# A mixture of experts: outputs stored as rows and gathered by tokens, weights in 2 MB transfers

### What does this kernel compute?

```python
def swiglu(h, w1, w3, w2):
    return (jax.nn.silu(h @ w1) * (h @ w3)) @ w2

def moe(h, router_w, router_b, w1, w3, w2):
    ...
    logits = (t @ router_w).astype(jnp.float32) + router_b.astype(jnp.float32)
    top_v, top_i = lax.top_k(logits, TOP_K)          # 2 of 8
    wts = jax.nn.softmax(top_v, axis=-1)
    gates = jnp.sum(jax.nn.one_hot(top_i, N_EXPERTS, dtype=jnp.float32) * wts[..., None], axis=1).astype(t.dtype)
    out = gates[:, 0:1] * swiglu(t, w1[0], w3[0], w2[0])
    for e in range(1, N_EXPERTS):
        out = out + gates[:, e:e + 1] * swiglu(t, w1[e], w3[e], w2[e])
    ...
# in trunk: w1, w3 are 1024 x 3584 and w2 is 3584 x 1024 for each expert
        x = x + g2 * ff
    return rmsnorm(x, final_g), kvs
```

### Which lines change?

An expert's `y_slot` is no longer spread by TensorE: it is stored into a DRAM tensor `y_rows`, four transfers for each expert, issued by SyncE during the next expert's loads. At the end each token fetches its two rows with indirect transfers on GpSimd, scales them by its gates, and the residual and the last norm are done on token rows. For this, TensorE turns `xT` and lays out the gate modulation as rows during the third expert. The rows of later rounds are cleared to zero once, early. The experts' weights come in transfers of 2 MB (two pieces each), into a ring of six pairs: three in `raw`, three in `raw_2`, which takes over the place of the dense layers' rounded copies.

```diff
-    rnd = sb("rnd", [P, 4 * KT * T], F32R)
-    w_lo = sb("w_lo", [P, STAGE, HALF], F32R)
-    with nc.sbuf_tensor("w_hi", [P, STAGE, HALF], F32R) as w_hi:
-        pass
+    with ExitStack() as rounded:
+        rnd = rounded.enter_context(nc.sbuf_tensor("rnd", [P, 4 * KT * T], F32R))
+        w_lo = rounded.enter_context(nc.sbuf_tensor("w_lo", [P, STAGE, HALF], F32R))
+        w_hi = rounded.enter_context(nc.sbuf_tensor("w_hi", [P, STAGE, HALF], F32R))
+    raw_2 = sb("raw_2", [P, RAW, HALF])
...
+    def pair_slot(t):
+
+        k = t % PAIR_SLOTS
+        if k < PAIR_SLOTS // 2:
+            at = (2, 0, 4)[k]
+            return raw_2[:, at:at + PAIR, :]
+        at = (4, 0, 2)[k - PAIR_SLOTS // 2]
+        return raw[:, at:at + PAIR, :]
...
-        def spread(given, y_ready_at):
-
-            pe.wait_ge(give_copied, given)
-            pe.wait_ge(y_out, y_ready_at)
-            for i in range(2):
-                for g in range(GROUPS):
-                    for j in range(STRIPS):
...
+        def side_rows(n):
...
+                if n < 4:
+                    last = pe.transpose(b[:, i * P:(i + 1) * P], xT[:, c, g * P:(g + 1) * P], ident)
+                else:
+                    last = mm(b[:, i * P:(i + 1) * P], mods[:, 1, 40 + c, g:g + 1].to_broadcast([P, P]), ident, True, True)
+            last.then_inc(aux_full, 1)
...
-                pe.wait_ge(raw_full[m % RAW], 16 * (m // RAW + 1) + 16 * (MOE_PIECES // RAW) * job)
-                return raw[:, m % RAW, :].rearrange("p (i n) -> p i n", i=2)
+                t = MOE_LOADS * job + i // PAIR
+                pe.wait_ge(moe_full[t % PAIR_SLOTS], 16 * (t // PAIR_SLOTS + 1))
+                return pair_slot(t)[:, i % PAIR, :].rearrange("p (i n) -> p i n", i=2)
...
-                    for g in range(GROUPS):
-                        for t in range(NG):
-                            c = g * T + t * P
-                            last = pe.transpose(ps[:, 6 + c // 512, c % 512:c % 512 + P],
-                                                give[:, t, g * P:(g + 1) * P], ident)
-                    last.then_inc(give_full, 1)
...
+            if n == LAST_DOWN + RAW + 1:
+                sp.wait_ge(*used_up[SPLIT.index(LAST_DOWN)])
+                sp.dma_start(pair_slot(0), moe_stream[0, 0]).then_inc(moe_full[0], 16)
+
+        def store_rows(job):
+
+            sp.wait_ge(y_out, job + 1)
+            at = job % EXPERTS * OWN_ROWS + job // EXPERTS * SLOTS
+            for j in range(STRIPS):
+                out = y_rows[at:at + SLOTS, j * QUARTER:(j + 1) * QUARTER].rearrange("(g m) n -> m g n", g=GROUPS)
+                sp.dma_start(out, y_slot[STRIP * j:STRIP * (j + 1)]).then_inc(y_stored, 16)
 
         def load_expert(job, e):
-            for i in range(MOE_PIECES):
...
-                sp.dma_start(raw[:, slot, :], moe_stream[i, e]).then_inc(raw_full[slot], 16)
+            for i in range(0 if job else 1, MOE_LOADS):
+                t = MOE_LOADS * job + i
...
+                sp.wait_ge(e_used, PAIR * (t + 1))
+                sp.dma_start(pair_slot(t), moe_stream[i, e]).then_inc(moe_full[t % PAIR_SLOTS], 16)
+                if e and i == PAIR_SLOTS:
+                    store_rows(job - 1)
...
+        pool.memset(tok[:], 0.0).then_inc(zeros_ready, 1)
+        pool.wait_ge(zeros_ready, 1)
+        for e in range(EXPERTS):
+            later = y_rows[e * OWN_ROWS + SLOTS:(e + 1) * OWN_ROWS, :].rearrange("(r p) d -> p r d", p=SLOTS)
+            pool.dma_start(later, tok[0:SLOTS]).then_inc(rows_clear, 16)
...
+        pool.wait_ge(rows_ready, 1)
+        for g in range(NG):
+            for c in range(2):
+                pool.indirect_dma_start(taken[:, g, c, :], None, y_rows,
+                                        bass.IndirectOffsetOnAxis(ap=row_idx[:, 2 * g + c:2 * g + c + 1], axis=0),
+                                        ).then_inc(got[g][c], 16)
...
+        dve.wait_ge(y_stored, 16 * STRIPS * EXPERTS)
+        dve.tensor_copy(row_idx[:], row_f.rearrange("p g c -> p (g c)")).then_inc(rows_ready, 1)
+        for g in range(NG):
+            dve.wait_ge(first_scaled, g + 1)
+            dve.wait_ge(got[g][1], 16)
+            sum_ = taken[:, g, 1, :]
+            link(dve.scalar_tensor_tensor(sum_, sum_, gate_2[:, g:g + 1], taken[:, g, 0, :], ALU.mult, ALU.add))
+            link(dve.tensor_tensor(sum_, sum_, gate_row[:, g, :], ALU.mult))
+            dve.tensor_tensor(x_tok[:, g, :], x_tok[:, g, :], sum_, ALU.add).then_inc(x_final, 1)
...
+            dve.scalar_tensor_tensor(tok[:, g, :], x_tok[:, g, :], rstd[:, g:g + 1], final_row, ALU.mult,
+                                     ALU.mult).then_inc(y_done, 1)
...
-    moe = np.empty((MOE_PIECES, EXPERTS, P, HALF), np.float32)
+    moe = np.empty((MOE_LOADS, EXPERTS, P, PAIR, 2, HALF // 2), np.float32)
```

More of the change, by code:

```diff
@@ L53 @@
 QUARTER = D // STRIPS
+PAIR = 2
+PAIR_SLOTS = 6
+RING = PAIR * PAIR_SLOTS
+MOE_LOADS = MOE_PIECES // PAIR
+OWN_ROWS = ROUNDS * SLOTS
 CONSTS = [("ident", P), ("ones", P), ("earlier", P), ("slot_ids", SLOTS), ("expert_ids", EXPERTS)]
@@ L160 @@
 N_SPLIT = len(SPLIT)
-assert MOE_PIECES % RAW == 0 and len(MOE_PLAN) == MOE_PIECES
+LAST_DOWN = max(n for n, piece in enumerate(PLAN) if piece[0] == "w2")
+assert MOE_PIECES % PAIR == 0 and len(MOE_PLAN) == MOE_PIECES
 ROWS = 4
@@ L194, in _build @@
     router_bias = sb("router_bias", [P, EXPERTS])
-    small = sb("small", [P, 176])
+    small = sb("small", [P, 192])
+    row_idx = sb("row_idx", [P, 2 * NG], U32)
+    y_rows = nc.dram_tensor("y_rows", (EXPERTS * OWN_ROWS, D), F32).ap()
     idx = sb("idx", [P, NG, 8], U32)
@@ L239, in _build @@
     take = region(BATCHES, NG, BATCH * SLOTS)
-    give = region(NG, GROUPS * P)
-    giveT = region(GROUPS, T)
-    acc = region(KT, T)
+    gate_row = region(NG, D)
+    final_row = region(D)
     moe_silu, moe_g = region(GROUPS, QUARTER), region(GROUPS, QUARTER)
@@ L245, in _build @@
     y_slot = region(GROUPS, QUARTER)
+    x_tok = hT[:].rearrange("p k t -> p (k t)").rearrange("p (g d) -> p g d", g=NG)
+    taken = raw[:, 0:NG, :].rearrange("p g (c d) -> p g c d", c=2)
     free[0] = 0
@@ L280, in _build @@
     chosen = small[:, 112:128].rearrange("p (g e) -> p g e", g=NG)
-    gates = small[:, 128:144].rearrange("p (g e) -> p g e", g=NG)
+    place = small[:, 128:144].rearrange("p (g e) -> p g e", g=NG)
     rank = small[:, 144:160].rearrange("p (g e) -> p g e", g=NG)
@@ L284, in _build @@
     most_f = small[:, 168:169]
+    row_f = small[:, 172:176].rearrange("p (g c) -> p g c", g=NG)
+    sq_sum = small[:, 176:178]
     ps = ctx.enter_context(nc.psum_tensor("ps", [P, 8, 512], F32))
     raw_full = [sem(f"raw_full{i}") for i in range(RAW)]
+    moe_full = [sem(f"moe_full{i}") for i in range(PAIR_SLOTS)]
     hi_done, lo_done = sem("hi_done"), sem("lo_done")
@@ L327, in _build @@
     y_out = sem("y_out")
[L328 to L331, removed]
-    out_kv, out_y = sem("out_kv"), sem("out_y")
-    CREDIT = RAW
+    y_stored = sem("y_stored")
+    aux_full, aux_copied = sem("aux_full"), sem("aux_copied")
+    in_final = sem("in_final")
+    zeros_ready, rows_clear = sem("zeros_ready"), sem("rows_clear")
+    rows_ready = sem("rows_ready")
+    got = [[sem(f"got{g}{c}") for c in range(2)] for g in range(NG)]
+    first_scaled = sem("first_scaled")
+    x_final, ssq_ready = sem("x_final"), sem("ssq_ready")
+    y_done = sem("y_done")
+    out_kv, out_y = sem("out_kv"), sem("out_y")
+    CREDIT = RING
+    def pair_slot(t):
[5 more added lines that the diff above has]
+        return raw[:, at:at + PAIR, :]
     def wide(b, rows):
@@ L753, in gather, with expert @@
             last.then_inc(hg_full, 1)
-        def spread(given, y_ready_at):
-            pe.wait_ge(give_copied, given)
-            pe.wait_ge(y_out, y_ready_at)
-            for i in range(2):
-                for g in range(GROUPS):
-                    for j in range(STRIPS):
[L762 to L768, removed]
+        def side_rows(n):
+            b = ps[:, 6 + n % 2, :]
+            if n == 0:
+                pe.wait_ge(hg_even, KT)
+                pe.wait_ge(hg_odd, KT)
+                pe.wait_ge(mods_done, 2 * 12)
+            elif n > 1:
+                pe.wait_ge(aux_copied, n - 1)
+            g, half = n // 2 % 2, n % 2
+            for i in range(4):
+                c = 4 * half + i
+                if n < 4:
[3 more added lines that the diff above has]
+            last.then_inc(aux_full, 1)
+        def expert(job, batch, e):
             at = [0]
@@ L805, in expert @@
                 up(0, q)
[L806 to L809, removed]
             for s in range(1, MOE_SLICES):
@@ L812, in expert @@
                     pe.wait_ge(e_g, MOE_SLICES * job + s - 1)
-                if s == 3 and spreads:
-                    pe.wait_ge(acc_added, 4 * (job + extra) + 4)
                 for q in range(4):
@@ L818, in expert @@
                         gather(batch + 1, 4 * (s - 3) + q, e // BATCH + 1)
```

(171 more changed lines are left out.)

5 lines of the change are left out of this document (removed).

### What did one profiled run look like?

The page is one execution under the profiler, slowest core; times in us unless marked ns, Lnnn a source line. Parts: engine busy times, 40 slices in busy tenths (PEclk is TensorE's granted clock), DMA queues, the critical chain, the costliest instruction groups (busy, mean ns, idle before and its releaser), DMA issues.

```text
span 1435.2 us, 44256 instructions
## 1 busy us (share of the span) xinstructions
PE 1383.2 (96%) x21168; PEld 990.8 (69%) x21168; DVE 370.5 (26%) x641; ACT 245.4 (17%) x340; POOL 11.4 (1%) x21
## 2 busy tenths in 40 slices
PE   5799999999989999999999999999999999999997
PEld 4789999999869766665566666666666666666665
DVE  1658554555343310111010111011012011111013
ACT  1534442333231300000000000000000000000002
POOL 0000000000000000000000000000000000000000
PEclk9899999999989699999999999999999999999998
DMA  9757578555437399998899999999999999999990
GB/s 353 305 204 294 221 292 334 215 179 191 157 119 294 118 358 405 404 379 317 348 367 391 408 378 395 413 395 366 412 393 385 404 405 366 407 407 371 398 403 34
DMA packets 65041, 465.84 MB, mean 325 GB/s; under 512 B 7332, under 2 KB 7624, under 8 KB 8920
## 3 DMA queue, kind: packets, MB, share of 16 engines
q1 hardware_dynamic: 64184, 460.69, 81.6%
q0 software_dynamic: 672, 2.27, 0.6%
HBM read 461.35 MB, written 1.57 MB: 323 GB/s over the span
## 4 chain that ended last, share of the span: by engine, by line
PE 92%; DMA 4%; ACT 2%; DVE 2%; issue 0%; SPq 0%; DVEq 0%; POOL 0%
PE ps L423 91%; DMA raw<-dense_stream 4%; ACT hT L976 1%; DVE w_lo L1095 1%; ACT w_hi L950 1%; PE ps L502 0%; PE ps L835 0%; PE ps L566 0%; DVE xT L1322 0%; ACT rnd L981 0%; SPq L875 0%; DVE xT L1404 0%; DVE hT L1184 0%; DVE arena L1389 0%; DVE ada_rows L1140 0%
## 5 line engine op out<-in xcount | busy, mean ns | idle before, releaser
L423 PE MATMUL ps<-raw,hg 128*32 128x256 f32 x10752 | 587.5, 379 | 0.0
L423 PEld LDWEIGHTS ps<-raw,hg 128*32 128x32 f32 x10752 | 347.9, 110 | 234.8 <-issue 6.7
L423 PE MATMUL ps<-rnd,w_hi 128*128 128x256 f32 x1632 | 303.2, 288 | 12.9 <-DVE rnd L1189 9.7
L423 PE MATMUL ps<-raw,arena 128*32 128x256 f32 x5376 | 296.2, 379 | 0.0
L423 PEld LDWEIGHTS ps<-rnd,w_hi 128*128 128x128 f32 x1632 | 258.1, 195 | 18.7 <-issue 11.0
L423 PEld LDWEIGHTS ps<-raw,arena 128*32 128x32 f32 x5376 | 173.8, 110 | 115.7 <-issue 1.9
L423 PE MATMUL ps<-rnd,w_lo 128*128 128x256 f32 x816 | 233.1, 286 | 0.0
L1419 DVE TENSOR_TENSOR arena<-ps,arena 64x768 f32<-64x768 f32 x48 | 46.1, 960 | 542.6 <-ACT arena L1047 542.5
L1047 ACT ACTIVATE arena<-ps 64x768 f32<-64x768 f32 x56 | 44.9, 802 | 698.7 <-PE ps L423 698.7
L423 PEld LDWEIGHTS ps<-rnd,w_lo 128*128 128x128 f32 x816 | 159.0, 195 | 0.0
L1095 DVE TENSOR_TENSOR w_lo<-raw,w_hi 128x2048 fp32r<-128x2048 f32 x53 | 121.3, 2291 | 132.4 <-ACT w_hi L950 132.4
(11 more groups left out here) (118 smaller groups left out, 388.5 us busy)
## 6 DMA issues: line engine op xcount, KB each, us to landing
raw<-moe_stream SPq DMA_DIRECT2D x336, 1024.0 KB, 7.0
raw<-dense_stream SPq DMA_DIRECT2D x101, 1024.0 KB, 7.6
out<-tok SPq DMA_DIRECT2D x4, 256.0 KB, 2.0
arena<-dft_constants POOLq DMA_DIRECT2D x1, 640.0 KB, 8.8
tok<-in_x_prompt SPq DMA_DIRECT2D x1, 512.0 KB, 6.4
tok<-in_x_sample SPq DMA_DIRECT2D x1, 512.0 KB, 7.8
arena<-bias_table POOLq DMA_DIRECT2D x1, 512.0 KB, 6.2
out<-arena POOLq DMA_DIRECT2D x2, 256.0 KB, 4.3
```

The costliest lines, as they stand in the source:

```text
L423: return pe.matmul(out, lhsT, rhs, start=first, stop=last, **kw)
```

### How fast was the old version?

| | before |
|---|---|
| median of 3 runs | 1435.12 us |
| profiled execution: time | 1437.01 us |
| profiled execution: span | 1435.2 us |
| PE busy | 1383.2 us (96%) |
| DVE busy | 370.5 us (26%) |
| ACT busy | 245.4 us (17%) |
| HBM read and written | 461.35 MB, 1.57 MB |

### What was predicted before the run?

The prediction took TensorE to set the expert stage's time, with transfers keeping ahead. About 20 us saved there, 3 us added at the end and nothing for the clearing gave 1418 us, 17 us faster, range 1409 to 1429.

### What happened to the run time?

Faster: a run takes 0.76% less time than it did.

The changed kernel takes 1427.2 us, the median of five runs (1424.55 to 1429.16), against 1438.05 us for the kernel before (five runs, 1435.04 to 1439.97). The ratio is 0.9924, with a 95% interval of 0.9905 to 0.9943: 10.9 us faster. The forecast was 1418 us, 17 us faster, with a range of 1409 to 1429.

A forecast was written before the change was run, and what follows sets the result against it.

The forecast's parts named there:

- 27 us leaving TensorE: Expert stage: seven spreads, 20.1 us, and the give matrices' transposes, 7.0 us, leave TensorE's path.
- 7.3 us of new products coming onto it: Third expert: 16 added transposes, about 2.3 us, and 16 broadcast products, put at 5 us, on TensorE.
- 20 us net: Expert stage: it ends about 20 us sooner after removed and added TensorE work are set against each other.
- the larger transfers and the deeper ring remove no wait: Expert weights: 2 MB transfers and the deeper ring remove no existing wait; they only hold the pace as demand rises.
- the transfers keep ahead although their share reads 9 tenths: Expert weights: a piece lands 7.0 us after issue, under three pieces' worth of PE work with a ring of seven.
- where transfers have room; I give it nothing: Dense layers, near 85 us: clearing 6.3 MB of rows was taken to cost no time.
- Forecast 3 us longer: Tail after the last weight piece: 22.4 us before, about 25 us after the change, with copies and waits.
- 2.5 were forecast: Tail: the store of the last expert's rows to DRAM takes about 2.5 us.
- instead of 9: Tail: four indirect gathers of 512 KB in a row on GpSimd take 9 us for all.
- the last group's 3.4: Tail: VectorE's sums for the last token group take about 3.4 us.
- the forecast's allowance for copies and waits: Tail: an unitemised part for copies and waits, included in the total of about 25 us.
- 0 - 20 + 3: Whole kernel: nothing for the clearing before the experts, about 20 us less in the expert stage, 3 us more at the end.

### Why was the prediction right in its direction and short of its size?

**The main cause.** The kernel became faster because 27 us of products and transposes left TensorE, which sets the pace of the experts. From the first expert product to the last copy of an expert's rows it took 911.6 us before and 891.3 after. With the same number and shapes of products and transposes put back, into banks that nothing reads, that stretch took 919.4 us, 28.1 more, and the whole kernel 1453.02 us. The prediction had 27 us leaving TensorE and 7.3 us of new products coming onto it, 20 us net. This step held: the new products measured 4.6 + 2.6 = 7.2 us, and the stretch became 20.3 us shorter.

**The transfers.** The prediction said that the larger transfers and the deeper ring remove no wait, and that the transfers keep ahead although their share reads 9 tenths. Both were measured: with the 2 MB transfers and the deeper ring alone, and the expert outputs still spread by TensorE, the kernel took 1438.5 us, 1.0003 of the kernel before; with the outputs stored as rows and the old ring of seven 1 MB pieces it took 1426.92 us, as fast as both together. The clue was in the profile before: a 1 MB piece landed 7.0 us after issue while TensorE used one in 2.6 us (48 products at 0.054 us), so by this estimate under three of seven were on their way at a time. The DMA share was 0.98 to 1.00 at 391 to 395 GB/s and 1.01 at 411: a share of 1.0 was not the most that the queues could move here. The Trainium skill, DMA: Bandwidth & Descriptors (Measured), gives 341 GB/s for a 1 MB transfer issued from GpSimd. With 1 MB pieces issued one behind the other from SyncE this case measured 410 to 411 GB/s, under another condition than that of the Trainium skill's figure. The Trainium skill, HBM Reference, Specifications (TRN2), says that a core streaming alone reaches about 425 GB/s. The changed kernel's 424 GB/s from 110 to 120 us agrees, and a window of the kernel before (10 to 20 us) reached 430.

**The step that failed: the clearing "where transfers have room; I give it nothing".** Eight transfers of 768 KB, 6.3 MB in all, zero the rows of later rounds from 88 us on. The averages had room there (a share of 0.61 from 110 to 120 us), but the clearing puts all of its bytes on the queues at once, and for some 30 us they moved 413 to 424 GB/s at a share near 1.0. A dense weight piece came late, ScalarE waited 5.2 us for it, VectorE for ScalarE, and TensorE 3.55 us for VectorE. Between 110 and 120 us TensorE was busy for 6.45 us where it had been for 10, and after the wait its granted clock was 0.50 for some 4 us, in which 64 products took 3.64 us that took 1.96 in the kernel before. By the start times of ScalarE's weight copies the changed kernel was 0.2 us ahead of the kernel before at 93 us and 5.7 us behind at 133 us. The Trainium skill, DMA: Bandwidth & Descriptors (Queues, rings and completion order), says that each DMA engine takes turns between the queues that have work. The landing time of the clearing's transfers, 19.1 us for 768 KB, beside delayed weights fits that, though no run here shows the turns themselves. With the clearing moved to 240 us, into the feed-forward layer, that wait was gone, the first expert product came at 503.6 us instead of 507.9 and the kernel took 1420.7 us instead of 1427.2. In the kernel before the queues moved 238 to 322 GB/s between 110 and 140 us, and 156 to 212 GB/s in the feed-forward layer between 260 and 300 us. There the same 6.3 MB cost TensorE no busy time.

**The end.** Forecast 3 us longer, it was 3.8 (26.2 against 22.4), but its parts were off in both directions, so the close total is in part luck. Stores to DRAM took 3.8 us to land where 2.5 were forecast. The wait for gathers was 6.8 us instead of 9, as VectorE starts after two of four. But VectorE then still had both token groups' sums to do, 7.5 us one after the other (1411.2 to 1418.7), where the forecast counted the last group's 3.4. The output took 3.1 us instead of 2. Most of what was missing was taken up by the forecast's allowance for copies and waits: its other terms add up to 20.4 of its 25 us, and of the 4.6 us left some 1.3 were needed.

**The sum.** +6.7 (dense layers) - 20.3 (experts) + 3.8 (end) = -9.8 us in the profiled executions, against a forecast of 0 - 20 + 3. The clearing accounts for the whole lag of the dense layers up to 377 us: there the changed kernel was 6.5 us behind, and with the clearing moved it was 1.3 us ahead of the kernel before (0.9 of that at 93 us already). Two other kernels that clear early, one with the old ring and one with the removed TensorE work put back, were 3.9 and 5.9 us behind at this point; the one with the new ring alone, which clears nothing, was 0.2 us ahead. The 2.4 us by which the experts still began late with the clearing moved arose behind it, where 32 products took 5.97 us instead of 3.73 at a lower granted clock; what made the clock fall there is not shown. The early 2 MB load of expert weights near 395 us was a suspect for the late start, but with it and without the clearing, in the kernel with the new ring alone, the experts began at 501.7 us, against 501.2 before.

### What carries over to other kernels?

When one engine is busy through a whole stage, count what leaves it and what comes onto it in the durations of the trace; that sum was right here to half a microsecond. Larger transfers and a deeper ring gained nothing where no wait for them stood in the trace. Side traffic that "has room" on average is to be priced by its burst: compare the bytes issued at once with what the weights' ring can wait out, and put it in the stretch where weights are used slowest. A DMA share of 1.0 was no proof of a limit here; the landing time of a transfer against the time in which it is used told more.

### What was not expected of the hardware?

- The DMA engines read a share near 1.0 both at 391 to 395 GB/s and, with the same 1 MB pieces, at 411 GB/s, while the median landing time rose only from 7.0 to 7.6 us.
- Four stores of 96 KB to DRAM, with nothing else on the queues, took 3.8 us from the first issue to the release of the engine that waited; their issue alone took 2.24 us. An indirect gather of 128 rows of 4 KB kept GpSimd about 0.95 us and landed in a median of 5.8 us.
- A wait of TensorE of 3.55 us put the kernel 5.7 us behind the kernel before at 133 us (0.2 us ahead at 93 us): right after the wait the granted clock was 0.50, and 64 products took 3.64 us that took 1.96 us in the kernel before.
